# Low and high weight products of an encoder trunk, issued two weight tiles at a time

**Profiler page.** One profiled execution on the slowest core, in us unless ns is written; L12 is line 12 of the kernel. 1 busy time (PEld: TensorE's weight loads), 2 busy tenths in 40 slices (PEclk: granted clock), 3 DMA queues, 4 the chain that ended last, 5 costly groups with the idle time before them and its releaser, 6 DMA issues.

```text
span 2176.8 us, 39816 instructions
## 1 busy us (share of the span) xinstructions
PE 2062.1 (95%) x13014; PEld 1790.2 (82%) x13014; DVE 1600.1 (74%) x2333; ACT 983.6 (45%) x1391; POOL 600.0 (28%) x686
## 2 busy tenths in 40 slices
PE   5979999998999999999999977989999999999997
PEld 4757877887888888888888876878888888888886
DVE  7766554777788888888777675778888888875655
ACT  5434344444444444444555513454444444444442
POOL 6991100590000000007888564510000000001221
PEclk9999999998999999999999988999999999999999
DMA  4535533453755555556778884545555555556664
GB/s 167 172 116 168 160 129 124 142 186 121 247 191 193 191 185 185 190 190 197 236 231 235 252 258 135 191 139 186 187 192 192 187 187 187 191 183 195 188 182 140
DMA packets 146680, 398.78 MB, mean 183 GB/s; under 512 B 22704, under 2 KB 47920, under 8 KB 146624
## 3 DMA queue, kind: packets, MB, share of 16 engines
q1 hardware_dynamic: 126176, 379.17, 55.3%
q10 hardware_dynamic: 20448, 18.88, 2.7%
HBM read 377.02 MB, written 18.87 MB: 182 GB/s over the span
## 4 chain that ended last, share of the span: by engine, by line
PE 44%; DVE 26%; issue 14%; POOL 7%; DVEq 3%; ACT 2%; DMA 2%; ACTq 1%; SPq 0%; POOLq 0%
PE bank L325 21%; PE bank L324 11%; DVE lo L305 9%; DVE cgv L1201 4%; DVE cgv L1198 3%; DVE sumt L339 3%; DVE th L1394 2%; ACT lowt L334 1%; DVE aa L1398 1%; DVE cgv L1393 1%; PE bank L1618 1%; PE bank L1620 1%; PE bank L1619 1%; DVEq L1201 1%; PE bank L321 1%
## 5 line engine op out<-in xcount | busy, mean ns | idle before, releaser
L325 PE MATMUL bank<-xx,hi 128*128 128x512 f32 x3420 | 1199.7, 393 | 0.0
L305 DVE TENSOR_TENSOR lo<-raw,hi 128x1024 fp32r<-128x1024 f32 x698 | 881.4, 1294 | 106.4 <-ACT hi L298 104.9
L324 PE MATMUL bank<-xx,lo 128*128 128x256 f32 x3420 | 957.4, 280 | 0.0
L298 ACT ACTIVATE hi<-raw 128x1024 fp32r<-128x1024 f32 x698 | 710.5, 1053 | 324.6 <-PE bank L325 254.9
L325 PEld LDWEIGHTS bank<-xx,hi 128*128 128x128 f32 x3420 | 642.3, 188 | 133.2
L324 PEld LDWEIGHTS bank<-xx,lo 128*128 128x128 f32 x3420 | 644.7, 189 | 10.9 <-issue 0.4
L325 PE MATMUL bank<-aa,hi 128*128 128x512 f32 x1344 | 467.7, 392 | 0.0
L324 PE MATMUL bank<-aa,lo 128*128 128x256 f32 x1344 | 376.1, 280 | 4.7 <-DVE lo L305 4.7
L325 PEld LDWEIGHTS bank<-aa,hi 128*128 128x128 f32 x1344 | 252.4, 188 | 54.4
L324 PEld LDWEIGHTS bank<-aa,lo 128*128 128x128 f32 x1344 | 252.4, 188 | 7.4 <-DVE lo L305 6.0
L1201 DVE SCALAR_TENSOR_TENSOR cgv<-sumt,par,cgv 128x255 f32<-128x255 f32 x368 | 179.5, 488 | 54.4 <-DVE cgv L1201 26.1
(11 more groups left out here) (333 smaller groups left out, 1968.2 us busy)
## 6 DMA issues: line engine op xcount, KB each, us to landing
raw<-in_up SPq DMA_DIRECT2D x344, 512.0 KB, 3.8
raw<-in_down SPq DMA_DIRECT2D x160, 448.0 KB, 4.1
raw<-in_w_in SPq DMA_DIRECT2D x98, 512.0 KB, 4.0
raw<-in_w_out SPq DMA_DIRECT2D x32, 512.0 KB, 3.4
raw<-in_down SPq DMA_DIRECT2D x32, 512.0 KB, 3.6
raw<-in_glu SPq DMA_DIRECT2D x32, 512.0 KB, 3.8
s_c<-cp ACTq DMA_DIRECT2D x16, 256.0 KB, 5.0
s_p<-ut ACTq DMA_DIRECT2D x32, 128.0 KB, 5.2
```

The lines of the kernel that those rows point to most:

```text
L298: A.activation(hi[:, s, :], raw[:, s, :], ACT.Copy).then_inc(hi_done, 1)
L305: V.tensor_tensor(lo[:, s, :], raw[:, s, :], hi[:, s, :].bitcast(f32), SUB).then_inc(lo_done, 1)
L324: TE.matmul(bank[:, L:], lo[:, s, w], x2[:, k, 0, :], start=False, stop=False)
L325: last = TE.matmul(bank[:, :], hi[:, s, w], x2[:, k, :, :], start=False, stop=k == total - 1)
```

**Timings so far.**

- time, median of 3 runs: 2178.53 us (2175.89 to 2179.95)
- profiled execution: time / span: 2178.51 / 2176.8 us
- PE busy: 2062.1 us, 95%
- PE weight loads busy: 1790.2 us, 82%
- VectorE busy: 1600.1 us, 74%
- ScalarE busy: 983.6 us, 45%
- granted clock, mean: 0.977
- products of L325 with `xx` / with `aa`: 3420 / 1344

**Task.**

```python
def conv_ffn(h, w_up, conv_w, conv_b, w_down):
    a = causal_dwconv(h @ w_up, conv_w, conv_b)
    gate, val = jnp.split(a, 2, axis=-1)
    return (jax.nn.silu(gate) * val) @ w_down
...
for layer in range(DEPTH):
    u = rmsnorm(h, norm_mix[layer])
    h = h + (even_mixer(u, ...) if layer % 2 == 0 else s5_mixer(u, ...))
    h = h + conv_ffn(rmsnorm(h, norm_ffn[layer]), ...)
return rmsnorm(h, norm_final)
```

**Change tried.** Inside a block, k is taken in steps of two: both low products, then both high products. The first k of a tile still begins with its high product. The number of products, their operands, the waits and the slot's release stay.

```diff
-                for x in range(nk):
-                    w = slice(x * P, x * P + P)
-                    if k == 0:
-                        TE.matmul(bank[:, :], hi[:, s, w], x2[:, k, :, :], start=True, stop=False)
-                        last = TE.matmul(bank[:, L:], lo[:, s, w], x2[:, k, 0, :], start=False, stop=False)
-                    else:
-                        TE.matmul(bank[:, L:], lo[:, s, w], x2[:, k, 0, :], start=False, stop=False)
-                        last = TE.matmul(bank[:, :], hi[:, s, w], x2[:, k, :, :], start=False,
-                                         stop=k == total - 1)
-                    k += 1
+                for x0 in range(0, nk, 2):
+                    x1 = min(x0 + 2, nk)
+                    w = [slice(x * P, x * P + P) for x in range(nk)]
+                    k0 = k - x0
+                    if k0 + x0 == 0:
+                        TE.matmul(bank[:, :], hi[:, s, w[0]], x2[:, 0, :, :], start=True, stop=False)
+                    for x in range(x0, x1):
+                        TE.matmul(bank[:, L:], lo[:, s, w[x]], x2[:, k0 + x, 0, :], start=False, stop=False)
+                    for x in range(x0, x1):
+                        if k0 + x > 0:
+                            last = TE.matmul(bank[:, :], hi[:, s, w[x]], x2[:, k0 + x, :, :], start=False,
+                                             stop=k0 + x == total - 1)
+                    k += x1 - x0
                 last.then_inc(block_used, 1)
```

**Outcome.** Run time went up by 0.84%.

The kernel became slower: 2195.84 us (2194.03 to 2197.63, 4 runs) against 2177.35 us (2175.89 to 2179.95, 4 runs), a ratio of 1.0084 with a 95% interval of 1.0066 to 1.0101. The difference of the medians is 18.5 us.

A forecast was written before the change was run, and what follows sets the result against it. The prediction took TensorE's gapless stream as the bound: unchanged pair costs plus 1 ns for each of 2172 foursomes, 2 us, meant no measurable change. It forecast 2180 us, range 2172 to 2192.

The forecast's parts named there:

- Where the change acts: Gapless stream of high and low products in a tile: TensorE is the bound, so only the distance between starts counts.
- What is moved: Products, weight loads, waits and release points stay the same; only neighbours change, so nothing else reaches the end.
- the price of the new neighbourhoods: Low-to-low 0.12 us and high-to-high 0.23 us, as in the old order, so a pair costs 0.35 us either way.
- 1 ns for each of the 2172 foursomes: Allowance for a difference the printed starts cannot resolve, over all tiles of 16 and 43 k: 2 us.
- The rival: Tile start's 0.71 against 0.70 us comes from neighbourhoods, not the bank's opening: 22 us more, 2200 us; slower: chance 0.24.

**Why the prediction was wrong.**

**The main cause.** The kernel lost 18.5 us because the change ended the alternation of narrow (256 columns) and wide (512 columns) products. With the widths left alternating and only the stationary tiles put in the new order the kernel took 2176.01 us; with only the widths in the new order it took 2196.34 us, both beside 2179.13 us of the kernel before on the same chip (these two kernels do not compute the reference's result). Per tile of 16 k that is 5.56 against 5.63 us, and the tiles of the changed kernel (60 ns more for 16 k, 167 ns more for 43 k) sum to 19.0 us.

**Where the change acts.** The prediction said that TensorE is the bound there and that only the distance between starts counts. That held: TensorE's idle time stayed at 114.7 us, and its busy time grew by the whole 15.9 us by which the spans of the profiled executions differ.

**What is moved.** It said that nothing is removed or added and that waits and release points stay where they are. That held too: the idle time before a tile's first product, all of it waits for `lo`, was 15.7 us before and 15.8 us after in the tiles of 16 k.

**The step that failed** was the price of the new neighbourhoods: the prediction took a pair, one low and one high product, to cost 0.35 us in either order. It was read from one tile start of the kernel before, where low stands beside low and high beside high once, in rows printed to 10 ns, and what the rounding might hide was set at 1 ns for each of the 2172 foursomes (two low and two high products) in which the change makes new neighbours. The measured cost is 18.5 us / 2172 = 8.5 ns per foursome. Steps rounded to 0.01 us and read one at a time can't show that, since a step of 230 and one of 234 ns both print as 0.23; starts many steps apart can.

**Why one instance misled even so.** Call a product whose predecessor has its own width a like neighbour; in the kernel before there are two in each tile, both at its start. What they cost need not fall in their own step alone. The timeline of the kernel before, at a tile's start, its middle (the low product of the ninth k) and the next tile's start:

```profile
953.09 0.39 PE L321 MATMUL bank<-xx,hi 128*128 128x512 f32 x1
...
955.87 0.28 PE L324 MATMUL bank<-xx,lo 128*128 128x256 f32 x1
...
964.21 0.40 PE L321 MATMUL bank<-xx,hi 128*128 128x512 f32 x1
...
967.00 0.28 PE L324 MATMUL bank<-xx,lo 128*128 128x256 f32 x1
```

The first half of these tiles takes 2.78 and 2.79 us, and the second half, to the tile starts at 958.64 and 969.78, takes 2.77 and 2.78 us. Read in the same way over the six tiles from 936.38 to 969.78 the first halves sum to 16.75 us and the second halves to 16.65 us, for the same eight narrow and eight wide products: 0.10 us / 6 = 17 ns a tile more in the half that follows the like neighbours. Setting the foursome at the start against two pairs right behind it therefore set a raised value against a raised value. That the 17 ns come from the like neighbours and not from something else at a tile's start is argued, not shown: with high and low strictly in turn, so with no like neighbour, every second tile from 921 to 978 us still had a first step of 0.26 in place of 0.23 us.

**Evidence that lay in the trace of before.** The value products of the same kernel (those of the value columns of `w_in`) are all 512 columns wide. They hold the activations and stream the weights, the other way round than the products that the change touches, so they are a hint and not a proof. Their timeline:

```profile
150.05 0.40 PE L1618 MATMUL bank<-hi,xx 128*128 128x512 f32 x1
...
150.52 0.40 PE L1620 MATMUL bank<-hi,xx 128*128 128x512 f32 x1
150.75 0.40 PE L1618 MATMUL bank<-hi,xx 128*128 128x512 f32 x1
...
151.46 0.40 PE L1618 MATMUL bank<-hi,xx 128*128 128x512 f32 x1
```

From the first row to the last it is six products: (151.46 - 150.05) / 6 = 0.235 us each, where a wide product among narrow ones steps 0.230 us, the mean over the up products of the kernel before from 700 to 990 us (a pair takes (941.42 - 935.87) / 16 = 0.347 us with high and low strictly in turn, and 0.353 us, that is 0.234 + 0.119, with them in runs).

**The rival.** The prediction also named a way to the other side: that the 10 ns seen at a tile's start belong to the neighbourhoods and not to the opening of the bank, which would give 2200 us. It was right in kind and had a part in a chance of only 0.24. In the changed kernel it is not the opening of the bank that costs. There the first eight k of a tile, which open the bank, and the next eight, which do not, take the same:

```profile
937.13 0.40 PE L323 MATMUL bank<-xx,hi 128*128 128x512 f32 x1
...
939.94 0.40 PE L325 MATMUL bank<-xx,lo 128*128 128x256 f32 x2
...
942.75 0.40 PE L323 MATMUL bank<-xx,hi 128*128 128x512 f32 x1
```

That is 2.81 us twice, against 5.55 / 2 = 2.775 us for eight k with high and low strictly in turn: some 10 ns for each of the eight foursomes in a tile of 16 k (5.627 us a tile after the change, less 5.55, is 0.08 us). The change cost 60 and not 80 ns a tile because the tile of before did not take 5.55 but 5.567 us, with 17 ns more in its first half than in its second. That the rival's 10 ns came out so near was in part luck, for it was one difference of rows printed to 10 ns.

**A product's own columns do not set its step.** At a granted clock of 1.00 a product of 512 columns stepped 0.230 us among narrow ones and 0.234 us among its like. The Trainium skill, "TensorE: Matmul & The Clock Gate", section "Back-to-back issue gap", gives the gap of an isolated product at the fast clock as N / 2.4 + 2.5 ns, a function of the product's own columns N alone; for 512 columns that is an estimate of 215.8 ns. By it every order of these products would take the same time. This stream does not follow it: both steps are above that estimate, and they differ with the neighbours' widths. The measurement decides.

**What stays open.** Why TensorE streams faster when widths alternate is not shown. The stationary buffer, shared activations and, for the narrow products, the bank's words are ruled out. The width of the moving operand was not separated from the length of the write that goes with it. Wide products in a row whose banks differ stand only in the value products, which change the bank at every third one (150.52 to 150.75 us above): that step had a mean of 234 ns over 76 cases from 190 to 256 us, and the steps inside a bank 235 and 231 ns, so the change of bank brought nothing there. Nor was the weight load under each product kept apart. Its record lasts 188 to 189 ns, longer than the step of a narrow product; that wide products in a row are slower too (0.234 us) speaks against the load alone, but in every run each product had a load of its own (13014 loads for 13014 products).

**What to carry to other kernels.**

An order of matmuls is not neutral even when count, operands and waits stay: in a gapless stream of these products, narrow (256 columns) and wide (512 columns) ones in turn ran 1.1% faster than in pairs. To price a reordering from a trace, divide the distance of starts that lie many steps apart by their number, in a stretch that repeats the wanted order (here the value products), and take several tiles together, since single tiles of one kernel differed by 0.04 us. Don't read single steps at the printed resolution. Where an effect of some nanoseconds multiplies by thousands, the resolution of the reading sets the range of the forecast.

**What the runs showed that was not expected.**

- The step of a matmul depends on its neighbours' widths: 0.230 us for 512 columns in turn with 256, 0.234 us in a run of its like; for 256 columns 0.117 to 0.118 and 0.119 us.
- The cost does not grow in proportion to the number of like neighbours. Tiles of 16 k took 5.55 to 5.57 us with none or two, 5.63 us with 16 and 5.65 us with 28. From 700 to 990 us TensorE finished 1670 products with high and low strictly in turn and 1670 in the kernel before, 1652 after the change, and 1644 with all low products of a block ahead of its high ones.
- The effect is probably not confined to the step of the like neighbour: in the kernel before, the eight k after a tile's start took 17 ns longer than the next eight, more than its two like steps by themselves show (0.12 and 0.23 us, the values of any other step at that resolution).
- Where the stationary tile comes from, the same buffer 512 bytes on or the other buffer, made no difference: the kernel took 2176.01 us with the widths in turn and the stationary tiles in the order of the change, 2196.34 us with the widths in pairs and the stationary tiles in the order of before.
- A tile can open with a step of 0.26 in place of 0.23 us and no idle time before it; with high and low strictly in turn every second tile from 921 to 978 us did, and why is not shown.
